# Gathering each expert's tokens as feature columns, with one exponential and paired closing products

## The chip, the cores and the metric

The kernel runs on one core of a Trainium2 chip. The metric is device microseconds of one execution. Before the change three runs took 1212.89, 1213.0 and 1215.32 us; their median is 1213.0 us. A separate profiled execution of the same kernel took 1215.39 us, of which 1213.3 us lie between its first and its last instruction (its span).

## The reference, cut to what matters

One residual layer on a sequence of 256 tokens of 2048 features: a gated mixer, then a mixture of 16 experts of which every token uses two, then a final normalization. The part the change touches is the router and the way the tokens of an expert reach its products:

```python
probs = jax.nn.softmax((xf @ router_w).astype(jnp.float32), axis=-1)
sel = (probs + router_b.astype(jnp.float32)).reshape(n, N_GROUPS, EXPERTS_PER_GROUP)
group_score = jnp.sum(lax.top_k(sel, TOP_K)[0], axis=-1)
grp = jnp.argmax(group_score, axis=-1).astype(jnp.int32)
...
idx = grp[:, None] * EXPERTS_PER_GROUP + loc.astype(jnp.int32)
...
def expert_block(args):
    xblk, e = args
    hid = jax.nn.silu(xblk @ w_gate[e]) * (xblk @ w_up[e])
    return hid @ w_down[e]
```

Everything is float32. The three weight matrices of an expert have 2048 x 1024 elements each, so an expert is 25.17 MB and all sixteen are 403 MB, each read once.

## The kernel before

The kernel is written by hand, engine by engine, with semaphores; each engine's order is the order of the code. It has two stages. In the mixer stage (to about 288 us) the weights `a_w_in` and `a_w_out` are split into a high and a low half and multiplied. In the expert stage the kernel walks over *items*: an item is up to 64 tokens (`TOK`) of one expert. Here there are 16 items, one per expert; item 0 is written out apart, items 1 to 13 are unrolled, item 14 is in a loop and item 15 is `last`.

An item on TensorE (function `item`, from L1259) has twelve units of 2 MB of weights each: eight of gate and up (`gate_or_up`, L1268) and four of down (L1338). Between the units stand small products: `scatter` (L1240) adds the result of the item before into the token rows, L1304 turns the placement matrix, L1324 turns the hidden activations, and two steps fetch the tokens of the *next* item. Those two steps are what changes:

- `gather` (L1222): `pick`, a 0/1 matrix of 64 columns (times the token's inverse norm), is the stationary operand, and half of the features of `x` stream past it, 512 columns at a time. The result is token rows in banks 6 and 7 of PSUM, the accumulators.
- The rows are copied to `x_row` in SBUF (ScalarE at L609, L611 and L622 for the first half of the features, VectorE at L957 for the second), and `transpose_rows` (L1231) turns them four blocks at a time, with a stride of four elements. `take_half` (L894) multiplies them by the gain into `xg_a` and `xg_b`, which the gate and up products use as stationary operand.

For item 0 the first half of the features is gathered in two pieces (`gather_half` L1207, `transpose_half` L1215, `take_features` L900), right behind the router; the second half is gathered inside item 0, behind units 1 and 2.

The router ahead of it is one chain: logits, maximum (L843), shift (L845), two exponentials with accumulated sums (L606), reciprocal (L848), selection scores (L850), ten small VectorE instructions to `assigned` (L874), the rank products on TensorE (L1194 to L1197), ranks in SBUF (L881), `pick` (L884). TensorE fills the time with products on the identity (`keep_warm`, L1018).

Weights arrive through SyncE's queue in the order of use. Item 0's first eleven units are loaded during the mixer stage and the router. Every later load waits (`step_done`, L411, L413, L379, L387) until TensorE has finished the unit whose buffer it overwrites; there are five buffers of 4 MB (`QUADS`). From item 2 on a load is 4 MB, two units; those of item 1 are 2 MB, the first of them two of 1 MB. `step_done` counts units over all items, so each load is tied to one unit of an earlier item.

After the last item the results are scattered by `scatter_first_half` (L1366) between the last down units (L1350), then scaled by the final norm and stored.

Of the kernel before, what the change touches and what calls it, by code (L numbers as in the profile page):

```python
# [15 lines left out]
def hybrid_trunk_kernel(nc, x_in, norm_mix_g, norm_ffn_g, final_g, a_w_in, a_v_gain, a_w_s, a_b_s,  # L16
# [38 lines left out]
    with ExitStack() as ctx:  # L55
# [20 lines left out]
        x_row = y[:, 0, :]  # L76
        squares = y[:, :, :].rearrange("p a c -> p (a c)")
        xg_a = sb("xg_a", [P, KD // 2, TOK])
# [107 lines left out]
        first_rows_gathered = sem("first_rows_gathered")  # L186
        first_rows_ready = sem("first_rows_ready")
        first_rows_transposed = sem("first_rows_transposed")
# [41 lines left out]
        row_a_ready = sem("row_a_ready")  # L230
        row_b_ready = sem("row_b_ready")
        row_transposed = sem("row_transposed")
# [255 lines left out]
        def _(pool):  # L488
# [25 lines left out]
            nc.gpsimd.tensor_copy(tok_of[:, :], tok_i[:, :]).then_inc(consts_ready, 1)  # L514
            nc.gpsimd.tensor_copy(e_idx[:, 0, :], e_i[:, :]).then_inc(consts_ready, 1)
# [10 lines left out]
        def _(act):  # L526
# [88 lines left out]
            def item(i, first=False, last=False):  # L615
# [4 lines left out]
                if not last:  # L620
                    act.wait_ge(gathered, i * 2 + 3)
                    nc.scalar.copy(x_row, bank[6][:, :]).then_inc(row_a_ready, 1)  # L622

# [52 lines left out]
        def _(dve):  # L676
# [155 lines left out]
            for b in range(NB):  # L832
# [6 lines left out]
            dve.wait_ge(consts_ready, 8)  # L839
# [3 lines left out]
            link(V.tensor_reduce(red[:, :, 0:1], bank[1][:, 0:NB * E].rearrange("p (b e) -> p b e", b=NB), AX.X,  # L843
                                 ALU.max))
            V.scalar_tensor_tensor(out=red[:, :, 1], in0=red[:, :, 0], scalar=-1.0, in1=rinv[:, 4:6],  # L845
                                   op0=ALU.mult, op1=ALU.mult).then_inc(shift_ready, 1)
            dve.wait_ge(exp_done, NB)
            link(V.reciprocal(red[:, :, 3:4], red[:, :, 2:3]))  # L848
            for b in range(NB):
                V.scalar_tensor_tensor(out=sel[:, b * GROUPS:(b + 1) * GROUPS, :].rearrange("p g k -> p (g k)"),  # L850
                                       in0=expd[:, b, :], scalar=red[:, b, 3:4], in1=rb[:, 0, :],
                                       op0=ALU.mult, op1=ALU.add).then_inc(chain, 1)
# [30 lines left out]
            for b in range(NB):  # L883
                last = V.tensor_scalar(pick[:, b, :], tok_of[:, 0:TOK], rank_of[:, b, 0:1], rinv[:, 4 + b:5 + b],  # L884
                                       ALU.is_equal, ALU.mult)
            last.then_inc(pick_ready, 1)

            def take_half(n, g):

                dve.wait_ge(row_transposed, 2 * n + (g + 1))  # L890

                dst = (xg_a, xg_b)[g][:, :, :].rearrange("p (h s) t -> p s h t", h=2)
                gain = row_gain[:, 8 * g:8 * g + 8].rearrange("p (h s) -> p s h", h=2)
                V.tensor_tensor(dst, bank[6 + g][:, :].rearrange("p (s h t) -> p s h t", s=4, h=2),  # L894
                                gain.unsqueeze(3).to_broadcast([P, 4, 2, TOK]), ALU.mult).then_inc(xg_ready, 1)

# [8 lines left out]
            for n in range(2, SEQ // TOK):  # L906
                link(V.scalar_tensor_tensor(out=extra[:, 0, :], in0=count, scalar=n * TOK + 0.5,
                                            in1=extra[:, 0, :], op0=ALU.is_gt, op1=ALU.add))
            link(V.tensor_tensor_scan(upto[:, 0, :], ones_row[:, :], extra[:, 0, :], 0.0, ALU.mult, ALU.add))
            V.tensor_scalar(before_last[:, :], upto[:, 0, E - 1:E], E - 2.0, None, ALU.add).then_inc(count_ready, 1)  # L910

            link(V.tensor_tensor(wsel[:, :, :], expd[:, :, :], assigned[:, :, :], ALU.mult))
# [4 lines left out]
            dve.wait_ge(first_rows_transposed, 1)  # L917
            take_features(0)
            dve.wait_ge(row_transposed, 1)
            take_features(1)  # L920
# [32 lines left out]
            def take_second_row(n):  # L953

                dve.wait_ge(gathered, n * 2 + 2)
                dve.wait_ge(row_transposed, n * 2 + 1)
                V.tensor_copy(x_row, bank[7][:, :]).then_inc(row_b_ready, 1)  # L957

            def item(i, first=False, last=False):
# [26 lines left out]
                else:  # L986
                    take_second_row(i + 1)
# [3 lines left out]
            take_second_row(0)  # L991
            take_half(0, 1)
# [17 lines left out]
        def _(pe):  # L1010
# [189 lines left out]
            def columns_of(cols, h):  # L1200
# [156 lines left out]
            for i in range(1, PLAIN):  # L1357
                item(i)
# [47 lines left out]
```

## Time and profile before

| what | value |
|---|---|
| median of three runs | 1213.0 us |
| profiled execution, device time | 1215.39 us |
| its span | 1213.3 us |
| TensorE (PE) busy | 1149.5 us, 95% |
| VectorE (DVE) busy | 372.2 us, 31% |
| ScalarE (ACT) busy | 110.3 us, 9% |
| chain that ended last | PE 64%, DMA 34% |
| read from HBM | 457.87 MB |
| mean granted TensorE clock | 0.989 |

### The profile page before, as it was taken

To read this page: it belongs to the slowest core of one execution; us is meant where nothing else is said; L and a number is where in the kernel's file an instruction comes from. 1 tells how busy PE (TensorE), PEld (TensorE's weight loads), DVE (VectorE), ACT (ScalarE), POOL (GpSimd) and SP (SyncE) were. 2 spreads that over 40 slices of the span, in tenths; PEclk is the share of its full clock that TensorE was granted. 3 is DMA by queue.
4 is the path that set the end of the run, shared out by engine and by line. 5 is a ranking of instruction groups with operands and counts; after the bars stand their busy time and mean duration, and the time that the engine had idled before them with its cause. 6 is when DMAs were issued, how large, how long until landed. Compare 5 with 4: busy or idle time off the path is not lost.

```text
span 1213.3 us, 12030 instructions
## 1 busy us (share of the span) xinstructions
PE 1149.5 (95%) x5203; PEld 524.5 (43%) x5203; DVE 372.2 (31%) x562; ACT 110.3 (9%) x187; POOL 6.6 (1%) x24
## 2 busy tenths in 40 slices
PE   9999999999999999999989898989889898989996
PEld 7888877887333333333323232323232333332321
DVE  7867788776122111111211111111111111111112
ACT  1303002012010000000000000000000100000003
POOL 0100000000000000000000000000000000000000
PEclk9999999999999999999999999999999999999998
DMA  9956544598999999999999999999999999999995
GB/s 356 351 177 209 181 172 162 203 404 334 368 429 434 429 432 431 430 431 432 432 432 432 431 431 431 432 432 431 431 431 432 432 432 431 432 431 428 425 417 225
DMA packets 36447, 460.70 MB, mean 380 GB/s; under 512 B 4376, under 2 KB 5936, under 8 KB 21680
## 3 DMA queue, kind: packets, MB, share of 16 engines
q1 hardware_dynamic: 36352, 459.97, 91.1%
q8 instruction: 41, 0.67, 0.2%
q14 instruction: 6, 0.05, 0.0%
q10 hardware_dynamic: 48, 0.01, 0.0%
HBM read 457.87 MB, written 2.10 MB: 379 GB/s over the span
## 4 chain that ended last, share of the span: by engine, by line
PE 64%; DMA 34%; DVE 1%; ACT 1%; issue 0%; ACTq 0%; SPq 0%; POOL 0%; POOLq 0%; DVEq 0%
PE bank L1268 23%; DMA blocks<-in_moe_w_gate 13%; DMA blocks<-in_moe_w_up 10%; PE bank L1338 9%; DMA late<-in_moe_w_up 5%; DMA blocks<-in_moe_w_down 4%; PE kept L1056 4%; PE kept L1058 4%; PE kept L1057 4%; PE bank L1056 3%; PE bank L1058 3%; PE bank L1057 3%; PE kept L1240 3%; PE kept L1222 2%; PE bank L1081 2%; DMA late<-in_moe_w_gate 2%
## 5 line engine op out<-in xcount | busy, mean ns | idle before, releaser
L1268 PE MATMUL bank<-blocks,xg_a 128*64 128x512 f32 x832 | 197.7, 619 | 21.7 <-DMA blocks<-in_moe_w_gate 20.2
L948 DVE TENSOR_TENSOR acc<-acc,kept 128x512 f32<-128x512 f32 x120 | 77.1, 684 | 453.2 <-PE kept L1240 453.2
L1338 PE MATMUL bank<-blocks,sil 128*64 128x512 f32 x800 | 176.4, 595 | 9.9 <-DMA blocks<-in_moe_w_down 9.9
L1268 PE MATMUL bank<-blocks,xg_b 128*64 128x512 f32 x752 | 166.5, 594 | 4.3 <-DMA blocks<-in_moe_w_up 2.9
L1268 PEld LDWEIGHTS bank<-blocks,xg_a 128*64 128x64 f32 x832 | 59.9, 141 | 153.2 <-issue 144.6
L705 DVE TENSOR_TENSOR w_lo<-blocks,w_hi 128x1024 fp32r<-128x1024 f32 x96 | 118.5, 1234 | 3.2
L1338 PEld LDWEIGHTS bank<-blocks,sil 128*64 128x64 f32 x800 | 55.7, 137 | 121.1 <-issue 102.5
L1268 PEld LDWEIGHTS bank<-blocks,xg_b 128*64 128x64 f32 x752 | 52.5, 137 | 115.6 <-issue 101.2
L975 DVE TENSOR_TENSOR sil<-sil,bank 128x512 f32<-128x512 f32 x16 | 11.0, 687 | 250.5 <-PE bank L1268 250.5
L698 DVE CAST w_hi<-blocks 128x1024 fp32r<-128x1024 f32 x96 | 66.6, 694 | 57.4 <-PE kept L1058 30.4
L1240 PE MATMUL kept<-y,back 64*128 64x512 f32 x240 | 67.7, 641 | 0.0
L1268 PE MATMUL bank<-late,xg_b 128*64 128x512 f32 x272 | 60.4, 595 | 2.2 <-DMA late<-in_moe_w_gate 1.8
L1222 PE MATMUL kept<-x,pick 128*64 128x512 f32 x248 | 59.3, 598 | 0.0
L1268 PE MATMUL bank<-late,xg_a 128*64 128x512 f32 x192 | 45.2, 614 | 5.6 <-DMA late<-in_moe_w_gate 5.3
L617 ACT ACTIVATE sil<-bank 128x512 f32<-128x512 f32 x16 | 9.6, 597 | 431.6 <-PE bank L1268 431.6
L1240 PEld LDWEIGHTS kept<-y,back 64*128 64x128 f32 x240 | 18.1, 184 | 48.7 <-issue 48.7
L1056 PE MATMUL kept<-w_hi,act_second 128*128 128x512 f32 x96 | 38.3, 399 | 0.0
L1056 PE MATMUL kept<-w_hi,act_first 128*128 128x512 f32 x96 | 38.2, 397 | 0.0
L1056 PE MATMUL bank<-w_hi,act_second 128*128 128x512 f32 x96 | 37.7, 393 | 0.1
L1268 PEld LDWEIGHTS bank<-late,xg_b 128*64 128x64 f32 x272 | 18.9, 137 | 42.9 <-issue 36.0
L1058 PE MATMUL kept<-w_hi,act_second 128*128 128x512 f32 x96 | 37.4, 390 | 0.0
L1058 PE MATMUL kept<-w_hi,act_first 128*128 128x512 f32 x96 | 37.4, 390 | 0.0
(211 smaller groups left out, 932.4 us busy)
## 6 DMA issues: line engine op xcount, KB each, us to landing
blocks<-in_moe_w_down SPq DMA_DIRECT2D x21, 4096.0 KB, 39.7
blocks<-in_moe_w_up SPq DMA_DIRECT2D x20, 4096.0 KB, 40.0
blocks<-in_moe_w_gate SPq DMA_DIRECT2D x19, 4096.0 KB, 40.2
blocks<-in_a_w_in SPq DMA_DIRECT2D x31, 1024.0 KB, 6.1
late<-in_moe_w_gate SPq DMA_DIRECT2D x6, 4096.0 KB, 33.3
late<-in_moe_w_up SPq DMA_DIRECT2D x6, 4096.0 KB, 40.4
blocks<-in_moe_w_gate SPq DMA_DIRECT2D x11, 2048.0 KB, 13.0
blocks<-in_moe_w_down SPq DMA_DIRECT2D x11, 2048.0 KB, 12.8
```

Source lines behind the costliest of these rows:

```text
L698: V.tensor_copy(w_hi[:, k % 2, :], raw).then_inc(hi_split, 1)
L705: V.tensor_tensor(w_lo[:, k % 2, :], raw, w_hi[:, k % 2, :].bitcast(f32), ALU.subtract)\
L948: V.tensor_tensor(acc[:, b, cols], acc[:, b, cols], bank[5 + j % 3][:, :], ALU.add)\
L975: V.tensor_tensor(hid[:, :], sil[:, :], bank[1][:, :], ALU.mult).then_inc(hid_ready, 1)
L1056: T.matmul(dst, hi, wh, start=(k == 0), stop=False)
L1057: T.matmul(dst, hi, wl, start=False, stop=False)
L1058: last = T.matmul(dst, lo, wh, start=False, stop=(k == KD - 1))
L1081: last = T.matmul(bank[2 * c + b][:, :], left(k)[:, 0, b * P:(b + 1) * P], right[:, k % 2, c * BANK:(c + 1) * BANK], start=(k == 0 and lef ...
L1222: last = T.matmul(bank[6 + jj][h * TOK:(h + 1) * TOK, :], pick[:, b, :], columns_of(x[:, b, jj * PIECE:(jj + 1) * PIECE], h), start=(b == ...
L1240: T.matmul(bank[5 + j % 3][:, :], back[h * TOK:(h + 1) * TOK, b * P:(b + 1) * P], y[h * TOK:(h + 1) * TOK, jj, :], start=True, stop=True). ...
L1268: ins = T.matmul(bank[unit // 2 % 2][c * TOK:(c + 1) * TOK, :], xg(unit // 4 * 8 + unit % 2 * 4 + s), weights[:, s * F + c * BANK:s * F + ...
L1338: ins = T.matmul(bank[2 + c // 2][at:at + TOK, :], hidden, weights[:, s * D + c * BANK:s * D + (c + 1) * BANK], start=(j == 0 and s == 0), ...
```

## The change

Four edits.

1. The tokens are gathered as columns. The stationary operand is now a 128 x 128 block of `x` itself, every eighth feature (stride of eight elements), and `pick` streams past it (64 columns). Eight strides times two token blocks give sixteen products per half of the features. The result already has features on the partitions, so the row copies and the transpositions go, and with them five semaphores. `take_half` and `take_features` read PSUM directly. For item 0 the whole first half is gathered right behind the router; the second half goes to bank 5, behind unit 1.
2. `pick` of item 0 is made straight from the ranks in PSUM, compared with `tok_far` (token number plus 1024, a new constant made on GpSimd); the ranks in SBUF follow behind it. On VectorE the features are taken ahead of parts of the table arithmetic.
3. The router uses one exponential over both token blocks, with the shift and the scale applied by two VectorE instructions ahead of it and the sum taken by a VectorE reduction behind it. The scores are multiplied by that sum instead of divided.
4. TensorE reads the number of items behind the unrolled items instead of ahead of item 0. In the closing part the third scatter product stands behind the third down unit, beside the fourth.

```diff
-            for b in range(NB):
-                nc.scalar.activation(expd[:, b, :], bank[1][:, b * E:(b + 1) * E], ACT.Exp, scale=rinv[:, 4 + b:5 + b],
-                                     bias=red[:, b, 1:2], accum_out=red[:, b, 2:3]).then_inc(exp_done, 1)
-            act.wait_ge(first_rows_gathered, 1)
-            nc.scalar.copy(x_row[0:TOK, :], bank[6][0:TOK, :]).then_inc(first_rows_ready, 1)
-            act.wait_ge(gathered, 1)
-            nc.scalar.copy(x_row[TOK:P, :], bank[5][TOK:P, :]).then_inc(row_a_ready, 1)
+            nc.scalar.activation(expd[:, :, :], expd[:, :, :], ACT.Exp).then_inc(exp_done, 1)
...
+            link(V.tensor_tensor(expd[:, :, :], logits, red[:, :, 0:1].to_broadcast([P, NB, E]), ALU.subtract))
+            V.tensor_tensor(expd[:, :, :], expd[:, :, :], rinv[:, 4:6].unsqueeze(2).to_broadcast([P, NB, E]), ALU.mult)             .then_inc(shift_ready, 1)
+            dve.wait_ge(exp_done, 1)
+            link(V.tensor_reduce(red[:, :, 2:3], expd[:, :, :], AX.X, ALU.add))
...
+            for b in range(NB):
+                last = V.tensor_scalar(pick[:, b, :], tok_far[:, :], bank[2][:, b * E:b * E + 1], rinv[:, 4 + b:5 + b],
+                                       ALU.is_equal, ALU.mult)
+            last.then_inc(pick_ready, 1)
...
+            def gather_features(dst, jj, steps):
+
+                for n, s in enumerate(steps):
+                    for b in range(NB):
+                        last = T.matmul(dst[:, n * TOK:(n + 1) * TOK], every(8, x[:, b, jj * PIECE:(jj + 1) * PIECE], s),
+                                        pick[:, b, :], start=(b == 0), stop=(b == NB - 1))
                 return last
-
-            def transpose_half(h):
...
-            def transpose_rows(n, jj):
-
-                pe.wait_ge((row_a_ready, row_b_ready)[jj], n + 1)
-                for s in range(4):
-                    last = T.transpose(bank[6 + jj][:, s * P:(s + 1) * P], every(4, x_row, s), ident[:, :])
-                last.then_inc(row_transposed, 1)
...
+            gather_features(bank[7], 0, range(4)).then_inc(first_half_gathered, 1)
+            gather_features(bank[6], 0, range(4, 8)).then_inc(gathered, 1)
...
                     if first and unit == 1:
-                        gather(1)
-                    if first and unit == 2:
-                        transpose_rows(0, 1)
+                        gather_features(bank[5], 1, range(8)).then_inc(gathered, 1)
...
-                    gather(0)
+                    gather_features(bank[6], 0, range(8)).then_inc(gathered, 1)
...
-                    gather(1)
-                    transpose_rows(i + 1, 0)
+                    gather_features(bank[7], 1, range(8)).then_inc(gathered, 1)
...
-            for n in range(3):
-                scatter_first_half(n)
+            scatter_first_half(0)
+            scatter_first_half(1)
             last_down(last_item, GU + 2)
+            scatter_first_half(2)
```

TensorE between the rank products and unit 1 of item 0, before (`kept` is a PSUM bank from 4 to 7, `bank` one from 0 to 3):

```order
L1018 MATMUL kept<-ident 128x128 x4
L1207 MATMUL kept<-x,pick 64x512 [waits pick_ready]
L1207 MATMUL kept<-x,pick 64x512 x3
L1215 MATMUL kept<-ident,y 128x64 [waits first_rows_ready]
L1215 MATMUL kept<-ident,y 128x64 x3
L1215 MATMUL kept<-ident,y 128x64 [waits row_a_ready]
L1215 MATMUL kept<-ident,y 128x64 x3
L1257 TENSOR_LOAD before_last [waits count_ready]
L1257 ISA x2
L1268 MATMUL bank<-blocks,xg_a 64x512 [waits single_loaded0,first_features_ready]
L1268 MATMUL bank<-blocks,xg_a 64x512 x7
L1268 MATMUL bank<-blocks,xg_a 64x512 [waits single_loaded1,xg_ready]
```

The same place now, on to the gather behind unit 1 and the start of unit 2:

```order
L999 MATMUL kept<-ident 128x128 x4
L1185 MATMUL kept<-pick,x 128x64 [waits pick_ready]
L1185 MATMUL kept<-pick,x 128x64 x15
L1216 MATMUL bank<-blocks,xg_a 64x512 [waits single_loaded0,first_features_ready]
L1216 MATMUL bank<-blocks,xg_a 64x512 x7
L1216 MATMUL bank<-blocks,xg_a 64x512 [waits single_loaded1,xg_ready]
L1216 MATMUL bank<-blocks,xg_a 64x512 x7
L1185 MATMUL kept<-pick,x 128x64 x16
L1216 MATMUL bank<-blocks,xg_a 64x512 [waits single_loaded2]
```

Four products and eight transpositions with two waits on ScalarE's copies, and the reading of the number of items, have become sixteen products with one wait. Behind unit 1 stand sixteen products where four stood, and behind unit 2 nothing.

TensorE from unit 7 of item 0 to the first down unit (`sil` holds the hidden activations), which is repeated in every item but the last, before:

```order
L1268 MATMUL bank<-late,xg_b 64x512 x7
L1222 MATMUL kept<-x,pick 64x512 x4
L1231 MATMUL kept<-ident,y 128x128 [waits row_a_ready]
L1231 MATMUL kept<-ident,y 128x128 x3
L1324 MATMUL kept<-ident,sil 128x128 [waits hid_ready]
L1324 MATMUL kept<-ident,sil 128x128 x3
L1231 MATMUL kept<-ident,y 128x128 [waits row_b_ready]
L1231 MATMUL kept<-ident,y 128x128 x3
L1338 MATMUL bank<-late,sil 64x512 [waits single_loaded8,hid_t_ready]
```

And now:

```order
L1216 MATMUL bank<-late,xg_b 64x512 x7
L1185 MATMUL kept<-pick,x 128x64 x16
L1269 MATMUL kept<-ident,sil 128x128 [waits hid_ready]
L1269 MATMUL kept<-ident,sil 128x128 x3
L1281 MATMUL bank<-late,sil 64x512 [waits single_loaded8,hid_t_ready]
```

The two groups of row transpositions are gone; nothing stands any more between the hidden transpositions and the down units, which wait for ScalarE's copy of them. The gather ahead of unit 6 changes likewise, from four products to sixteen.

TensorE in the closing part, before (L1350 is a down unit of the last item, L1366 a scatter product):

```order
L1366 MATMUL bank<-y,back 128x512 [waits y_ready]
L1366 MATMUL bank<-y,back 128x512 x2
L1350 MATMUL bank<-blocks,sil 64x512 [waits quad_loaded4]
L1350 MATMUL bank<-blocks,sil 64x512 x7
L1375 REGISTER_ALU
L1366 MATMUL bank<-y,back 128x512 [waits acc_added]
L1350 MATMUL bank<-blocks,sil 64x512 [waits last_half_loaded5]
```

And now:

```order
L1311 MATMUL bank<-y,back 128x512 [waits y_ready]
L1311 MATMUL bank<-y,back 128x512
L1293 MATMUL bank<-blocks,sil 64x512 [waits quad_loaded4]
L1293 MATMUL bank<-blocks,sil 64x512 x7
L1311 MATMUL bank<-y,back 128x512
L1321 REGISTER_ALU
L1311 MATMUL bank<-y,back 128x512 [waits acc_added]
L1293 MATMUL bank<-blocks,sil 64x512 [waits last_half_loaded5]
```

The four scatter products stand two and two instead of three and one.

## Rows read from the trace of the kernel before

**Rows 1.** Page, part 2: GB/s of all DMA in 40 slices of the span.

```profile
GB/s 356 351 177 209 181 172 162 203 404 334 368 429 434 429 432 431 430 431 432 432 432 432 431 431 431 432 432 431 431 431 432 432 432 431 432 431 428 425 417 225
```

**Rows 2.** Chain that ended last, items 0 and 1: start us, us, what.

```profile
301.28 8.78 PE bank L1268 x32
310.07 1.72 PE kept L1222 x8
...
315.22 0.68 PE kept L1231 x4
...
326.71 1.87 PE kept L1222 x8
...
335.45 1.72 PE kept L1222 x8
...
339.44 13.88 PE bank L1338 x64
353.32 3.43 PE bank L1268 x16
356.75 1.06 PE kept L1240 x4
...
379.13 1.87 PE kept L1222 x8
...
387.87 1.72 PE kept L1222 x8
...
391.79 13.88 PE bank L1338 x64
405.67 3.43 PE bank L1268 x16
```

**Rows 3.** Timeline of SyncE's queue, 300 to 420 us: start, us, line, tiles, count.

```profile
304.21 0.33 SPq L411 DMA_DIRECT2D blocks<-in_moe_w_gate  x1
...
398.85 0.33 SPq L387 DMA_DIRECT2D blocks<-in_moe_w_up  x1
```

**Rows 4.** DMA issues, 314:317 and 398:400 us: KB, us from issue to landing.

```profile
blocks<-in_moe_w_down SPq DMA_DIRECT2D x1, 2048.0 KB, 9.6
...
blocks<-in_moe_w_up SPq DMA_DIRECT2D x1, 4096.0 KB, 15.6
```

**Rows 5.** A stretch: engines' busy us and counts, then granted clock, DMA share, GB/s.

```profile
304.00:305.00 1.00, 1.00 (x6) 0.45 (x4) 0.90 (x4) 0.00 (x0) 0.00 (x0) 0.50 0.19 82
```

**Rows 6.** Timeline of the router, 278 to 312 us: start, us, engine, line, tiles, shapes.

```profile
291.39 0.19 DVE L843 TENSOR_REDUCE red<-bank 128x2 f32<-128x32 f32 x1 [1.33 <-PE bank L1187]
...
291.90 0.36 ACT L606 ACTIVATE expd<-bank,red,rinv 128x16 f32<-128x16 f32 x1
...
292.94 0.38 DVE L850 SCALAR_TENSOR_TENSOR sel<-expd,red,rb 128x16 f32<-128x16 f32 x2
...
297.09 0.20 PEld L1207 LDWEIGHTS kept<-x,pick 128*64 128x64 f32 x4
```

**Rows 7.** Timelines of PEld (290.5:295.5) and PE (287.45:288.2): stationary blocks of 128 columns.

```profile
290.64 0.52 PEld L1187 LDWEIGHTS bank<-fold,rw 128*128 128x128 f32 x4 [0.97 <-ACT rw L603]
291.08 4.55 PEld L1018 LDWEIGHTS kept<-ident 128*128 128x128 f32 x40
...
287.28 1.00 PE L1042 MATMUL kept<-ident,x 128*128 128x128 f32 x7
```

**Rows 8.** Line L1042: duration ns min/median/max, first and last start.

```profile
L1042 PEld LDWEIGHTS kept<-ident,x x32: 196/211/218, 261.9 to 287.9; 128*128 128x128 f32 x32
L1042 PE MATMUL kept<-ident,x x32: 270/284/370, 262.1 to 288.0; 128*128 128x128 f32 x32
```

**Rows 9.** Chain that ended last, closing part, and TensorE's timeline at item 15.

```profile
1191.66 1.98 PE bank L1366 x6
...
1197.23 1.05 PE bank L1366 x2
...
1142.83 3.65 PE L1268 MATMUL bank<-blocks,xg_a 128*64 128x512 f32 x16 [0.84 <-DMA blocks<-in_moe_w_gate]
```

More of the change, by code:

```diff
@@ L619, in item @@
                 nc.scalar.copy(back[:, :], bank[5][:, 0:SEQ]).then_inc(back_ready, 1)
-                if not last:
-                    act.wait_ge(gathered, i * 2 + 3)
-                    nc.scalar.copy(x_row, bank[6][:, :]).then_inc(row_a_ready, 1)
                 act.wait_ge(hid_transposed, i + 1)
@@ L880, in _, with take_second_features @@
             dve.wait_ge(ranks_done, 1)
+            for b in range(NB):
+                last = V.tensor_scalar(pick[:, b, :], tok_far[:, :], bank[2][:, b * E:b * E + 1], rinv[:, 4 + b:5 + b],
+                                       ALU.is_equal, ALU.mult)
+            last.then_inc(pick_ready, 1)
             link(V.tensor_scalar(rank_of[:, :, 0:E], bank[2][:, 0:NB * E].rearrange("p (b e) -> p b e", b=NB),
                                  -FAR, None, ALU.add))
[L883 to L886, printed above, removed]
             def take_half(n, g):
[L890 to L895, printed above, removed]
+                dve.wait_ge(gathered, 2 * n + (g + 1))
+                V.tensor_tensor((xg_a, xg_b)[g][:, :, :], bank[6 + g][:, :].rearrange("p (s t) -> p s t", s=8),
+                                row_gain[:, 8 * g:8 * g + 8].unsqueeze(2).to_broadcast([P, 8, TOK]), ALU.mult)\
+                 .then_inc(xg_ready, 1)
+            def take_second_features():
+                dve.wait_ge(gathered, 2)
+                V.tensor_tensor(xg_b[:, :, :], bank[5][:, :].rearrange("p (s t) -> p s t", s=8),
+                                row_gain[:, 8:16].unsqueeze(2).to_broadcast([P, 8, TOK]), ALU.mult).then_inc(xg_ready, 1)
             def take_features(h):
@@ L1198, in _ @@
             last.then_inc(ranks_done, 1)
-            def columns_of(cols, h):
-                return cols.rearrange("p (n h s) -> p n h s", h=2, s=4)[:, :, h, :]
-            def gather_half(h):
-                for b in range(NB):
-                    last = T.matmul(bank[6 - h][h * TOK:(h + 1) * TOK, :], pick[:, b, :], columns_of(x[:, b, 0:PIECE], h),
-                                    start=(b == 0), stop=(b == NB - 1))
-                return last
-            def transpose_half(h):
-                rows = slice(h * TOK, (h + 1) * TOK)
-                for s in range(4):
-                    last = T.transpose(bank[7 - h][:, s * TOK:(s + 1) * TOK], every(4, x_row[rows, :], s), ident[rows, rows])
-                return last
-            def gather(jj):
-                for b in range(NB):
-                    for h in range(2):
-                        last = T.matmul(bank[6 + jj][h * TOK:(h + 1) * TOK, :], pick[:, b, :],
-                                        columns_of(x[:, b, jj * PIECE:(jj + 1) * PIECE], h),
-                                        start=(b == 0), stop=(b == NB - 1))
-                last.then_inc(gathered, 1)
-            def transpose_rows(n, jj):
-                pe.wait_ge((row_a_ready, row_b_ready)[jj], n + 1)
-                for s in range(4):
-                    last = T.transpose(bank[6 + jj][:, s * P:(s + 1) * P], every(4, x_row, s), ident[:, :])
-                last.then_inc(row_transposed, 1)
+            def gather_features(dst, jj, steps):
[3 more added lines that the diff above has]
+                                        pick[:, b, :], start=(b == 0), stop=(b == NB - 1))
+                return last
             def scatter(added_before, parts):
@@ L1325, in item @@
                 ins.then_inc(hid_transposed, 1)
-                if not last:
-                    transpose_rows(i + 1, 1)
                 pe.wait_ge(hid_t_ready, i + 1)
@@ L1358, in _ @@
                 item(i)
+            pe.wait_ge(count_ready, 1)
+            last_item = pe.value_load(before_last[0:1, 0:1], min_val=E - 2, max_val=MAX_ITEMS - 2) + 1
             with pe.Fori(PLAIN, last_item) as i:
```

46 lines of the change are left out of this document (12 added, 34 removed).

## The prediction

> **What bounds the kernel now.** I read the page's transfer rate first: from the twelfth slice of 40 it stands at 428 to 434 GB/s to near the end, and only in slices nine to eleven (243 to 334 us) does it read 404, 334 and 368 [rows 1]. An item's weights are 25.17 MB, so at 432 GB/s an item costs the transfers 58.3 us. The chain of waits comes next. TensorE needs 405.67 - 353.32 = 52.35 us for item 1 [rows 2], less than the transfers; so it eats up the eleven preloaded units and then waits for weights. The transfers set the end, once they run without a gap. What a change is worth is therefore whether the transfers lose or gain time early, while TensorE still decides when a buffer comes free, plus what it does behind the last load.
>
> The third view is SyncE's queue. A 2 MB load issued at 315.25 us into a nearly empty queue landed after 9.6 us. Its own share at full rate is 2.10 MB / 432 = 4.86 us, so 4.74 us is the way there and back. A 4 MB load thus needs 9.71 + 4.74 = 14.45 us if nothing stands before it. The one issued at 398.85 us, tied to item 1's tenth unit, took 15.6 us [rows 3, 4]: only 1.15 us of other work was queued ahead of it. If that issue comes more than 1.15 us later, the transfers stand idle, and nothing later gives the time back.
>
> **The new gather.** Each of its products loads a 128-column block of x at a stride of eight and streams 64 columns past it. Sixteen products are 32 records. What does one cost? Products with only 16 moving columns stand four records in 0.52 us, so the load sets the pace there; 40 records on the identity, contiguous, take 4.55 us, 0.114 each [rows 7]. Blocks of x at a stride of four (transpositions) follow each other by (1.00 - 0.28) / 6 = 0.12 us [rows 7, 8]. No row has a stride of eight. I take the nearest, 0.12, which makes G = 32 x 0.12 = 3.84 us for half of the features. Bounds: 0.114 (G = 3.65) and one strided load unhidden, 0.211 (G = 6.75) [rows 8].
>
> The Trainium skill ("SBUF — State Buffer", Door 1, on 16-byte cachelines) says that an access which crosses to a new 16-byte line pays. With float32 a stride of four and one of eight both use a line per element, so by that rule both cost the same, G = 3.84; no run here shows the stride of eight.
>
> **Part by part, as shifts of TensorE's work against before.**
>
> *Router.* Before, from the end of the maximum (291.39 + 0.19) to the scores at 292.94: 1.36 us. Now two VectorE instructions, one exponential and a sum, at 0.19, 0.19, 0.36 and 0.19 with five handovers of 0.03: 1.08 us, so 0.28 less [rows 6]. Making pick from PSUM leaves out one instruction of about 0.2 us, of which the identity products hide about half. The gather then starts 0.4 us earlier, at 297.09 - 0.41 = 296.68.
>
> *First step.* Before it starts at 301.28 [rows 2]. Now at 296.68 + 3.84 + 0.03 = 300.55; taking the first quarter's features lies beside the second eight products. Shift -0.73.
>
> *Clock.* Item 0's first 32 records took 8.78 us; 64 down records take 13.88, so 32 take 6.94 [rows 2]. The granted clock was 0.50 there, 1.2 GHz [rows 5], after TensorE had waited for row copies and done transpositions. Those waits are gone: -1.84. If the clock falls all the same, this returns.
>
> *Item 0's fetching.* Before: 1.72 (310.07), 0.68 (315.22), 1.87 (326.71), 1.72 (335.45), then 339.44 - 337.17 = 2.27 to the down units: 8.26 us [rows 2]. Now three gathers, 0.15 for a change of shape, and a tail of 1.33 in which TensorE turns the hidden activations (0.65) and waits for ScalarE's copy (0.68), which the row transpositions used to cover: 3 x 3.84 + 1.48 = 13.00. Shift +4.74.
>
> *Item 1 and later.* Before: 1.87 + 1.72 + (391.79 - 389.59) = 5.79 us [rows 2]. Now 2 x 3.84 + 1.48 = 9.16. Shift +3.37 per item; an item becomes 55.72 us, still below 58.3.
>
> *At the issue of 398.85 us:* -0.73 - 1.84 + 4.74 + 3.37 = +5.54, in general 6G - 17.50. Less the 1.15 of queued work, the transfers end 4.39 us later. Each later item adds 3.37 to the shift, but before the queue also grew by 58.3 - 52.35 = 5.9 us per item, so no later issue decides. Earlier issues have a smaller shift (+2.2 to the end of item 0), which leaves less than this even without slack.
>
> *Closing part.* Three scatters took 1.98 us, the fourth 1.05; a pair side by side takes 1.06 [rows 2, 9]. Two pairs: 3.03 - 2.12 = 0.9 less. The chain goes through TensorE there, so I charge no wait for the last loads; one would take back at most the 0.9.
>
> *Nothing:* the later reading of the item count stands before item 14, where TensorE waits for weights; without that wait it would cost about 1 us. ScalarE's and VectorE's copies lay beside TensorE.
>
> **Sum:** +4.39 - 0.9 = +3.5 us. On the profiled execution 1215.39 becomes 1218.9; that execution lay 2.4 us above the median, so on the median I predict 1216.5 us.
>
> **The rivals.**
>
> *The gather is cheaper or the queue deeper.* At G = 3.65 the sum is 4.40 - 1.15 - 0.9 = +2.3; with 2 us more of queued work than the landing time tells it is +1.5. For it: the 9.6 us is one load. Time 1211 to 1215.4, not to be told from before. Chance 0.26.
>
> *The earlier start decides, faster.* The refill issued at 304.21 us would go at 300.55 + 1.72 + 0.2 = 302.5, 1.7 us earlier, into the hole where the rate fell to 82 GB/s [rows 3, 5]. If the transfers keep that lead and only the closing part is added, 1213.0 - 1.7 - 0.9 = 1210.4; with the clock's stretch wholly gained, 1209.9. It decides if 6G - 17.50 is below 1.15, so G below 3.11, 0.097 per record, or if the queue holds 5.5 us at 398.85. Against it: no load row is under 0.11. Chance 0.14.
>
> *TensorE becomes the bound.* Item 15 started at 1142.83 [rows 9]. TensorE alone would now reach it at 296.71 + G + (43.42 + 3G) + 14 x (48.04 + 2G) = 1012.7 + 32G: 1135.6 at G = 3.84, against the transfers' 1142.83 + 4.39 = 1147.2. So 11.6 us in 14 items, 0.83 each, is all the room. It decides from G = 4.29, 0.134 per record. Place: the gathers, at a stride of eight slower than at four; or the clock falling behind the thin gather and the wait for ScalarE, at 1.84 in every item: 1135.6 + 25.8 = 1161.4, so +17.6 and 1230.6 us. With the load unhidden, G = 6.75: 1228.7, so +85 and 1298 us. For it: the shift costs little room. Against: four-strided blocks keep 0.12, and no row shows the clock down behind row transpositions in items 0 and 1, whose down units take 13.88 us each [rows 2]. Chance 0.12, of which 0.03 for the unhidden load.
>
> The Trainium skill ("TensorE: Matmul & The Clock Gate", The mechanism) says that a weight load overlaps running products only when the row group differs; here all are full height. By that rule the last time would hold. The identity products disagree: load and 128 moving columns together come every 0.114 us [rows 7].
>
> **How the numbers follow.** Forecast (1215 to 1220) 0.48, then 0.26, 0.14, 0.12. Runs of this kernel spread so that 0.2%, 2.4 us, is about what can be told from no change: 1210.6 to 1215.4 is "same". The forecast's 0.48 is slower but for 0.05; the cheap gather is the same but for 0.01; of the early start 0.12 is faster, 0.02 the same; TensorE's bound is slower. Faster 0.13, same 0.32, slower 0.55. The range 1211 to 1228 leaves out most of the early start and the dearest of the TensorE cases; the forecast's own is 1215 to 1220.
>
> **What would show it.** Gather records 0.12 us apart, 3.8 us per half of the features. First step near 300.5 with the clock at 1.00 through 306. Item 1 about 55.7 us long. The load tied to item 1's tenth unit issued about 5.5 us later and landing after about 14.5 us, with a dip of the rate before it. Longer items than 58 us, or a rate that never dips between 340 and 420 us, make the prediction wrong; so does a first-unit refill that pulls every later load ahead.

## The result and the profile after

The changed kernel takes 1404.01 us, the median of four runs (1401.72 to 1405.09); the kernel before took 1213.66 us beside it. The ratio is 1.156, with an interval of 1.155 to 1.158. The forecast was 1216.5 us with a range of 1211 to 1228. The sign was right and the size was far off: 190 us instead of 3.5.

The page of the kernel after: from part 2 the granted clock and the transfer rate in 40 slices, from part 4 the shares of the chain, and from part 5 the gather's weight loads (busy us, mean ns of one, idle time before them).

```profile
PEclk9999999998898989898888889897979797979799
...
GB/s 362 291 201 186 180 152 225 373 303 298 290 369 284 433 311 423 316 428 312 427 316 426 317 424 315 420 327 393 344 375 370 349 388 330 360 238 368 429 415 79
...
PE 98%; ACT 1%; DVE 0%; issue 0%; ACTq 0%; POOL 0%; POOLq 0%
...
L1185 PEld LDWEIGHTS kept<-pick,x 128*128 128x128 f32 x1024 | 246.8, 335 | 13.0 <-issue 13.0
```

Before, the rate stood at 428 to 434 GB/s from the twelfth slice to near the end [rows 1]; now it swings between 238 and 433 up to the last slice, and 98% of the chain is TensorE. The rival "TensorE becomes the bound" is what happened. The weight load of a gather record lasts 335 ns, where the transpositions that priced it lasted 211 [rows 8].

The chain that ended last, items 0, 1 and the start of 2 (start us, us, engine, line and count); it answers to [rows 2]. The row of L611 is from the same chain, between 360 and 364 us.

```profile
297.23 7.64 PE kept L1185 x32
304.87 8.22 PE bank L1216 x32
313.09 7.83 PE kept L1185 x32
...
362.10 0.59 ACT sil L611
...
405.44 7.63 PE kept L1185 x32
413.07 8.73 PE bank L1216 x32
421.80 7.82 PE kept L1185 x32
...
431.15 16.82 PE bank L1281 x64
...
473.79 7.63 PE kept L1185 x32
```

From one first gather to the next an item takes 473.79 - 405.44 = 68.35 us; items longer than 58 were one of the prediction's own signs of being wrong. Half the features cost 7.63 to 7.83 us (0.238 to 0.245 a record). Two other pieces grew as well: the two units behind the first gather, 8.73 us for 32 records, and the 64 down records, 16.82 where they took 13.88 [rows 2]. The windows tell why (length, busy us and count of PE, PEld, VectorE, ScalarE and GpSimd, then granted clock, DMA share, GB/s):

```profile
301.00:309.00 8.00, 8.00 (x31) 5.01 (x32) 4.33 (x18) 1.28 (x1) 0.00 (x0) 0.61 0.46 184
...
340.00:344.00 4.00, 4.00 (x18) 4.00 (x19) 0.00 (x0) 0.00 (x0) 0.00 (x0) 0.67 1.04 446
344.00:348.00 4.00, 4.00 (x13) 1.42 (x14) 0.00 (x0) 0.00 (x0) 0.00 (x0) 0.50 0.79 340
...
364.00:368.00 4.00, 4.00 (x12) 1.04 (x10) 0.00 (x0) 0.00 (x0) 0.00 (x0) 0.50 0.00 0
```

The granted clock falls while TensorE is in the gather (0.67 from 340 to 344 us) and stands at 0.50, 1.2 GHz, when the products behind it begin; TensorE was busy all the while. Ahead of the down units it waits for ScalarE's copy (L611), the tail that the prediction put at 0.68 us. From 364 to 368 us the transfers even rest (0 GB/s), since the buffers come free too late. The load tied to item 1's tenth unit, issued at 398.85 us before [rows 3], is issued here at 441.15 (SyncE's queue):

```profile
441.15 0.33 SPq L382 DMA_DIRECT2D blocks<-in_moe_w_up  x1
```

### The profile page after: what moved, and what is told of

It is laid out like the page before. It is cut to its first block, busy times and chain, and to the rows that moved or that the text cites. A ratio compares the mean times of both kernels' runs of the same rounds, so it can differ in the third digit from the quotient of the medians.

```text
span 1402.0 us, 13252 instructions
## 1 busy us (share of the span) xinstructions
PE 1378.8 (98%) x5839; PEld 748.5 (53%) x5839; DVE 361.3 (26%) x547; ACT 99.8 (7%) x167; POOL 8.1 (1%) x25
## 4 chain that ended last, share of the span: by engine, by line
PE 98%; ACT 1%; DVE 0%; issue 0%; ACTq 0%; POOL 0%; POOLq 0%
PE bank L1216 34%; PE bank L1281 18%; PE kept L1185 18%; PE kept L1195 5%; PE kept L1037 3%; PE kept L1039 3%; PE kept L1038 3%; PE bank L1037 3%; PE bank L1039 3%; PE bank L1038 3%; PE bank L1062 2%; PE bank L1293 1%; PE kept L1269 1%; PE kept L999 1%; ACT sil L611 1%; PE bank L1103 0%
## 5 line engine op out<-in xcount | busy, mean ns | idle before, releaser
L1185 PEld LDWEIGHTS kept<-pick,x 128*128 128x128 f32 x1024 | 246.8, 335 | 13.0 <-issue 13.0
L1185 PE MATMUL kept<-pick,x 128*128 128x64 f32 x1024 | 251.1, 420 | 0.0
L1281 PE MATMUL bank<-blocks,sil 128*64 128x512 f32 x800 | 209.1, 687 | 8.2 <-ACT sil L611 8.2
L1216 PE MATMUL bank<-blocks,xg_a 128*64 128x512 f32 x832 | 191.8, 604 | 0.0
L1216 PE MATMUL bank<-blocks,xg_b 128*64 128x512 f32 x752 | 185.3, 648 | 0.0
L1281 PEld LDWEIGHTS bank<-blocks,sil 128*64 128x64 f32 x800 | 63.5, 158 | 147.7 <-issue 135.8
L1216 PE MATMUL bank<-late,xg_b 128*64 128x512 f32 x272 | 67.0, 648 | 0.0
L1281 PE MATMUL bank<-late,sil 128*64 128x512 f32 x144 | 40.5, 725 | 2.0 <-ACT sil L611 2.0
L1037 PE MATMUL kept<-w_hi,act_second 128*128 128x512 f32 x96 | 38.3, 398 | 0.0
L1037 PE MATMUL kept<-w_hi,act_first 128*128 128x512 f32 x96 | 38.2, 397 | 0.0
```

The lines of the kernel that those rows point to most:

```text
L1037: T.matmul(dst, hi, wh, start=(k == 0), stop=False)
L1185: last = T.matmul(dst[:, n * TOK:(n + 1) * TOK], every(8, x[:, b, jj * PIECE:(jj + 1) * PIECE], s), pick[:, b, :], start=(b == 0), stop=(b ...
L1216: ins = T.matmul(bank[unit // 2 % 2][c * TOK:(c + 1) * TOK, :], xg(unit // 4 * 8 + unit % 2 * 4 + s), weights[:, s * F + c * BANK:s * F + ...
L1281: ins = T.matmul(bank[2 + c // 2][at:at + TOK, :], hidden, weights[:, s * D + c * BANK:s * D + (c + 1) * BANK], start=(j == 0 and s == 0), ...
```

## The experiments

Two things are to be told apart: the price of a record, and the fall of the clock. A third question is whether the rest of the sum was right. Ratios are against runs of the kernel before on the same chip, whose medians lay at 1213.6 and 1213.77 us.

### The rest of the sum: a contiguous gather

```diff
-  last = T.matmul(dst[:, n * TOK:(n + 1) * TOK], every(8, x[:, b, jj * PIECE:(jj + 1) * PIECE], s),
+  last = T.matmul(dst[:, n * TOK:(n + 1) * TOK], x[:, b, jj * PIECE + s * P:jj * PIECE + (s + 1) * P],
                   pick[:, b, :], start=(b == 0), stop=(b == NB - 1))
```

> The changed kernel with one change: the gathered blocks of x are 128 neighbouring features instead of every eighth one (the features then meet the wrong weight rows; the amount of work is the same). Theory 1, the stride makes the loads dear: gather records 0.111 to 0.114 us apart instead of 0.238, half of the features in 3.6 us instead of 7.6 to 7.8. Then if the clock also stays up, an item is about 55.3 us, the transfers decide again, and by the prediction's slack sum (6G - 17.5 - 1.15 - 0.9 at G = 3.6) the time is about 1216 us. If the clock still falls behind a gather that streams 64 columns per load, an item is 58 to 60 us and the time 1235 to 1255 us. Rival, loads of any 128-column block in this product are dear (two passes, thin streaming): spacing stays 0.2 us or more and the time near 1404 us.

It took 1216.88 us, ratio 1.0026 (1.0017 to 1.0035): 3.1 us slower (2.1 to 4.2 by its interval). Its chain, the load tied to item 1's tenth unit in SyncE's queue, and its row of weight loads:

```profile
296.87 3.52 PE kept L1185 x32
300.39 7.02 PE bank L1216 x32
...
340.82 13.95 PE bank L1281 x64
...
380.58 3.52 PE kept L1185 x32
...
403.15 0.33 SPq L382 DMA_DIRECT2D blocks<-in_moe_w_up  x1
...
L1185 PEld LDWEIGHTS kept<-pick,x 128*128 128x128 f32 x1024 | 116.8, 192 | 13.0 <-issue 13.0
```

At 0.11 a record most of the rest of the prediction comes out: the first step at 300.39 (forecast 300.55), no fall of the clock (it averages 0.995), the down units at 13.95, and an item of 55.20 us, since the same gather of item 0 stands at 325.38 in this chain (the formula 48.04 + 2G gives 55.3 with the measured 3.52 and 3.71). The tenth-unit load goes out 4.3 us behind the 398.85 of [rows 3], and 6G - 17.50 gives 4.2 with the measured halves, three of 3.52 and three of 3.71 or 3.72; less 1.15 and 0.9 that makes +2.2 us, at the lower end of the interval. The stride alone makes the other 187 us: no other line differs from the changed kernel.

### Is it the step from four to eight? Strides of four and two

```diff
-  every(8, x[:, b, jj * PIECE:(jj + 1) * PIECE], s)
+  every(4, x[:, b, jj * PIECE + s // 4 * BANK:jj * PIECE + (s // 4 + 1) * BANK], s % 4)      # stride four
+  every(2, x[:, b, jj * PIECE + s // 2 * 256:jj * PIECE + (s // 2 + 1) * 256], s % 2)        # stride two
```

> The changed kernel with blocks of x at a stride of four instead of eight (features in another order than the weights, same work). Theory 1, the price follows the distance between elements, so that the step of the prediction failed in going from four to eight: 0.12 to 0.13 us per record as in the transpositions, 3.8 to 4.2 us per half of the features, 1217 to 1225 us unless the clock falls (then up to 1260). Rival, the price of a strided load is the same at four and eight, but a product loads dearer than a transposition: 0.238 us, 1400 to 1405 us as in the changed kernel.

> The changed kernel with blocks of x at a stride of two (features in another order than the weights, same work). Two elements share a 16-byte line. Theory: the load costs as a contiguous one, 0.111 us per record, an item 55.2 us and the time 1216 to 1218 us as with neighbouring features. Rival, the price rises with every step of the stride: 0.15 to 0.2 us per record, half of the features in 4.8 to 6.4 us, 1235 to 1320 us.

Stride four took 1396.35 us, ratio 1.1495 (1.1478 to 1.1513); stride two 1219.11 us, ratio 1.0042 (1.0027 to 1.0058). The weight loads of L1185 at stride four, and at stride two:

```profile
L1185 PEld LDWEIGHTS kept<-pick,x 128*128 128x128 f32 x1024 | 241.4, 329 | 13.0 <-issue 13.0
```

```profile
L1185 PEld LDWEIGHTS kept<-pick,x 128*128 128x128 f32 x1024 | 123.1, 196 | 13.0 <-issue 13.0
```

The loads last 329 and 335 ns at strides four and eight, 196 at two and 192 contiguous. So the theory that the step from four to eight is what costs falls, and so do the 1235 to 1320 us of a price that rises from stride two on. The times lie just outside what was expected for them, 1400 to 1405 us at stride four by the rival and 1216 to 1218 at stride two. The error was not to read a stride of eight from one of four; the load of a product at stride four already lasts 329 ns, where that of a transposition at stride four lasts 211 [rows 8].

### The clock: the picks streamed twice

```diff
-  last = T.matmul(dst[:, n * TOK:(n + 1) * TOK], every(8, x[:, b, jj * PIECE:(jj + 1) * PIECE], s),
-                  pick[:, b, :], start=(b == 0), stop=(b == NB - 1))
+  m = 1 if n * TOK + 2 * TOK > BANK else 2
+  last = T.matmul(dst[:, n * TOK:(n + m) * TOK].rearrange("p (m t) -> p m t", m=m),
+                  every(8, x[:, b, jj * PIECE:(jj + 1) * PIECE], s),
+                  pick[:, b:b + 1, :].to_broadcast([P, m, TOK]), start=(b == 0), stop=(b == NB - 1))
```

> The changed kernel, but each gather product streams the 64 picked columns twice (128 columns, the second copy lands in the next slot and is overwritten there; the result is the same). Loads stay as they are. Theory 1, the clock falls because TensorE streams little between these loads: with twice the streaming it stays at 1.00 behind the gathers, units 6 and 7 come back from 8.9 to 6.9 us and the down units from 16.8 to 13.9, an item from 68.3 to about 63.4 us, the time to about 1330 us; gather spacing stays 0.238 us. Rival, the clock falls for the wait and the transpositions behind the gather or for the loads themselves: 68.3 us and 1404 us as before.

At least seven of eight products now stream 128 columns (`m` is 2). The kernel took 1330.25 us, ratio 1.0958 (1.0941 to 1.0975): 73.8 us less than the changed kernel, although TensorE does more. The chain of item 0 and the start of item 1's gather, and a window:

```profile
333.53 7.55 PE kept L1186 x32
341.08 7.02 PE bank L1219 x32
...
357.04 13.95 PE bank L1284 x64
...
396.81 7.55 PE kept L1186 x32
...
340.00:348.00 8.00, 8.00 (x37) 3.15 (x36) 0.00 (x0) 0.00 (x0) 0.00 (x0) 1.00 0.79 299
```

The records come as slowly as before (7.55 us), but the clock stays at 1.00, the units behind the gather take 7.02 us and the down units 13.95. TensorE's wait for ScalarE's copy is still there, so that wait alone doesn't bring the clock down. What differs is the gather: the clock fell with 64 columns behind each strided load, and stayed up with 128 here and with 64 behind a contiguous load in the run above. An item is 396.81 - 333.53 = 63.28 us, some 5 less than in the changed kernel; 15 items make some 75, and 73.8 were measured. The remaining 1330.25 - 1216.88 = 113.4 us are the loads' own.

### Why a transposition was the wrong neighbour: two measuring stretches

```diff
-            keep_warm(4, 20)
+            keep_warm(4, 8)
+            for st in (1, 2, 3, 4, 8, 16):
+                for b in range(NB):
+                    for s in range(2):
+                        T.matmul(bank[4][:, 0:TOK], x[:, b, :][:, s:s + 127 * st + 1:st], ident[:, 0:TOK], start=True, stop=True)
+            keep_warm(4, 8)
+            for st in (1, 2, 3, 4, 8, 16):
+                for b in range(NB):
+                    for s in range(4):
+                        T.transpose(bank[4][:, 0:P], x[:, b, :][:, s:s + 127 * st + 1:st], ident[:, :])
+            keep_warm(4, 8)
```

> The kernel before with a measuring stretch in place of the twenty identity products behind the logits (its time is longer by the stretch and says nothing). Products that stream 64 columns and transpositions that stream 128, each with a stationary 128-column block of x at strides of 1, 2, 3, 4, 8 and 16 elements. Theory, what is dear is a product's load that finds one element per 16-byte line: products 0.111 us per record at stride 1, about 0.235 at 4, 8 and 16; transpositions 0.11 at 1 and 0.12 at 4, 8 and 16. By the rule of the Trainium skill, page SBUF, State Buffer, section Door 1, two elements per line are enough, so stride 2 costs as stride 1. Rival, the distance counts: each step from 2 to 16 is dearer than the one before, and transpositions at 8 cost about 0.2.

Each stride is eight records. Rows of PEld's timeline, one for each stride, which starts with the first load of that stride (start us, us; the count leaves out the last loads of the eight): products at strides 1, 2, 3, 4, 8 and 16, then transpositions at 4, 8 and 16, and the identity products behind them.

```profile
292.81 0.86 PEld L1194 LDWEIGHTS kept<-ident,x 128*128 128x128 f32 x7
293.70 0.90 PEld L1194 LDWEIGHTS kept<-ident,x 128*128 128x128 f32 x7
294.65 1.29 PEld L1194 LDWEIGHTS kept<-ident,x 128*128 128x128 f32 x7
296.02 1.72 PEld L1194 LDWEIGHTS kept<-ident,x 128*128 128x128 f32 x7
297.88 1.76 PEld L1194 LDWEIGHTS kept<-ident,x 128*128 128x128 f32 x7
299.79 1.62 PEld L1194 LDWEIGHTS kept<-ident,x 128*128 128x128 f32 x7
...
308.13 0.81 PEld L1199 LDWEIGHTS kept<-ident,x 128*128 128x128 f32 x6
309.09 0.76 PEld L1199 LDWEIGHTS kept<-ident,x 128*128 128x128 f32 x6
310.00 0.87 PEld L1199 LDWEIGHTS kept<-ident,x 128*128 128x128 f32 x7
310.90 0.31 PEld L1018 LDWEIGHTS kept<-ident 128*128 128x128 f32 x2
```

The distance between starts over eight gives a record's price. Products: (293.70 - 292.81) / 8 = 0.111 us at stride one, 0.119 at two, 0.171 at three, (297.88 - 296.02) / 8 = 0.233 at four and (299.79 - 297.88) / 8 = 0.239 at eight. Transpositions: (309.09 - 308.13) / 8 = 0.120 at four, 0.114 at eight, 0.113 at sixteen. The stride doubles a product's load and hardly touches a transposition's. The expected prices at four and eight held; a product's sixteen is a little cheaper, 0.218 instead of 0.235, and three, for which nothing was expected, lies between two and four. The rival falls: the price doesn't rise with every step, and transpositions at eight don't cost 0.2.

The Trainium skill ("SBUF — State Buffer", Door 1) says that elements in the same 16-byte line come at full rate and that two of them per line are enough. For products the trace agrees: nearly free at stride two, dear at four and eight with one element per line. For transpositions it doesn't: with one element per line too they take 0.120 and 0.114 us. Counted in such lines, strides two, three and four touch 64, 96 and 128 of them, and 0.119, 0.171 and 0.233 us are 1.86, 1.78 and 1.82 ns a line.

The other stretch asks about the type and the number of moving columns. It stands ahead of the last product of the in-projection; eight products for each setting, on one tile seen as fp32r, float32 or bfloat16.

```diff
...
+            odd = (KD - 1) % 2
+            for kind, scale, at in ((f32r, 1, 0), (f32, 1, 0), (bf16, 2, 1)):
+                wts, mov = (t[:, odd, :].bitcast(kind) for t in (w_hi, w_lo))
+                for st in (1, 4, 8):
+                    for n in range(8):
+                        a = at + n % 4 * (scale if kind is bf16 else 1)
+                        T.matmul(bank[4][:, 0:TOK], wts[:, a:a + 127 * st * scale + 1:st * scale], mov[:, at:at + 63 * scale + 1:scale], start=True, stop=True)
+            wts = w_hi[:, odd, :].bitcast(f32)
+            mov = w_lo[:, odd, :].bitcast(f32)
+            for st, cols in ((8, 16), (8, 128), (8, 256), (1, 256)):
+                for n in range(8):
+                    T.matmul(bank[4][:, 0:cols], wts[:, n % 4:n % 4 + 127 * st + 1:st], mov[:, 0:cols], start=True, stop=True)
```

> The kernel before with a measuring stretch ahead of the last in-projection product (its results go to a free bank and are not used): blocks of one tile loaded as weights at strides 1, 4 and 8 with 64 moving columns, once as fp32r, once as float32, once as bfloat16 (the same byte distances), eight records each; then float32 at stride 8 with 16, 128 and 256 moving columns, and at stride 1 with 256. What is open is why a product's strided load costs twice a transposition's. Theory A: a float32 product takes its weight block twice, a transposition, an fp32r and a bfloat16 product once. Then fp32r and bfloat16 records at strides 4 and 8 come every 0.12 us or less, float32 ones every 0.235. Theory B: every product pays the whole price, whatever its type. Then fp32r, and bfloat16, come every 0.235 us too. Both expect that the pace at stride 8 hangs on the load alone: the same 0.235 to 0.24 with 16, 64 and 128 columns; with 256 contiguous columns I estimate 0.21 to 0.22 (twice 0.11), so 256 columns at stride 8 should come in the same 0.24 as 64. The time of the whole, some 10 to 20 us above before, says nothing.

PEld's timeline again, each row from the first load of a setting: fp32r at strides 1 and 8; float32 at 1 and 4; bfloat16 at a distance of 32 bytes (one load of the setting before is in its row); float32 at stride 8 with 16, 128 and 256 columns; contiguous with 256. Then three windows, of float32 contiguous, at stride 8 with 128 columns, and at stride 8 with 256.

```profile
288.71 0.97 PEld L1175 LDWEIGHTS kept<-w_lo,w_hi 128*128 128x128 f32 x8
...
291.46 1.76 PEld L1175 LDWEIGHTS kept<-w_lo,w_hi 128*128 128x128 f32 x7
293.36 3.30 PEld L1175 LDWEIGHTS kept<-w_lo,w_hi 128*128 128x128 f32 x15
296.75 3.60 PEld L1175 LDWEIGHTS kept<-w_lo,w_hi 128*128 128x128 f32 x15
...
305.19 0.54 PEld L1175 LDWEIGHTS kept<-w_lo,w_hi 128*128 128x128 bf16 x7
305.75 3.65 PEld L1180 LDWEIGHTS kept<-w_lo,w_hi 128*128 128x128 f32 x15
309.55 3.70 PEld L1180 LDWEIGHTS kept<-w_lo,w_hi 128*128 128x128 f32 x15
313.38 3.66 PEld L1180 LDWEIGHTS kept<-w_lo,w_hi 128*128 128x128 f32 x15
317.19 3.23 PEld L1180 LDWEIGHTS kept<-w_lo,w_hi 128*128 128x128 f32 x15
...
294.10:296.70 2.60, 2.60 (x14) 2.60 (x13) 0.00 (x0) 0.00 (x0) 0.00 (x0) 0.50 0.00 0
...
310.20:313.00 2.80, 2.80 (x13) 2.80 (x13) 0.00 (x0) 0.00 (x0) 0.00 (x0) 0.50 0.00 0
313.70:316.90 3.20, 3.20 (x14) 3.20 (x15) 0.00 (x0) 0.00 (x0) 0.00 (x0) 1.00 0.00 0
```

fp32r costs what float32 costs per record: (293.36 - 291.46) / 8 = 0.238 at stride eight. Theory A, that only a float32 product takes its block twice, falls for fp32r. bfloat16 comes every 0.062 us (305.75 - 305.19 = 0.56 us for nine), so B, the whole price for every type, falls too. What the two agreed on holds: 16, 128 and 256 columns come at 0.238, 0.239 and 0.238 (16 records each), so at stride eight the load alone sets the pace, and a transposition's lower price doesn't come from its 128 columns. Behind a contiguous load 256 columns need 0.216 a record, as estimated, although a down unit streams 512 behind 64 loaded columns in 13.95 / 64 = 0.218; no run settles why. Why a transposition's four-byte load is spared the doubling stays open too; the rows show only that it is.

### The other edits without the gather, the pairs alone, and a delay

```diff
 # kernel before, with every edit but the new gather (one exponential, pick from PSUM, count read later, pairs)
 # kernel before, with only this
-            for n in range(3):
-                scatter_first_half(n)
+            scatter_first_half(0)
+            scatter_first_half(1)
             last_down(last_item, GU + 2)
+            scatter_first_half(2)
 # kernel before, with identity products behind unit 3 of item 0
+                    keep_warm(4, 24)
```

> The kernel before with every edit but the new gather: one exponential, pick straight from PSUM, the item count read behind the unrolled items, scatters in two pairs. Rows are copied and transposed as before. Theory 1 (terms of the prediction): router 0.28 and pick 0.1 earlier, 0.25 from the item count, closing part 0.9 less, in all 0.9 to 1.6 us faster, 1211.9 to 1212.8 us. Rival: the two extra VectorE steps cost what the second exponential saved and the closing part waits for its last loads, no change (1213.4 to 1214 us).

> The kernel before with the closing scatters in two pairs and nothing else. The prediction's term: 3.03 us for three and one become 2.12, so 0.9 us faster, about 1212.9 us against 1213.8. Rival: the third down unit then starts before its weights have landed and the pair gives nothing, 1213.8 us.

> The kernel before with 24 extra identity products (48 records of 0.114 us, 5.5 us) on TensorE behind unit 3 of item 0, and nothing else. It tests the prediction's rule that TensorE time lost early reaches the end less the work queued at the tightest load (1.15 us): theory 1218.0 to 1218.3 us (4.3 to 4.5 us slower). Rival, the queue holds enough to cover it, since TensorE waits for weights from item 6 on: no change, 1213.8 us. Rival, no slack at all: 5.5 us slower, 1219.3 us.

The edits without the gather took 1211.08 us, ratio 0.9975 (0.9964 to 0.9986): 2.7 us less than before (1.7 to 4.4), more than the 0.9 to 1.6 expected, and faster than both kernels. (The earlier place of the features on VectorE hangs on the new gather and isn't in that run.) The pairs alone took 1212.89, ratio 0.9995 (0.9986 to 1.0004), which can't be told from no change, nor from the 0.9 us expected. The delay took 1218.96, ratio 1.0046 (1.0031 to 1.0062). Rows of the edits' run (SyncE's queue, then the closing chain), of the pairs' (SyncE's queue), and of the delay's (chain, SyncE's queue, a window):

```profile
396.59 0.33 SPq L388 DMA_DIRECT2D blocks<-in_moe_w_up  x1
...
1188.50 1.13 PE bank L1365 x4
...
1193.21 1.06 PE bank L1365 x4
```

```profile
397.79 0.33 SPq L387 DMA_DIRECT2D blocks<-in_moe_w_up  x1
```

```profile
318.16 5.55 PE kept L1018 x48
...
403.24 0.33 SPq L387 DMA_DIRECT2D blocks<-in_moe_w_up  x1
...
300.00:306.00 6.00, 5.63 (x29) 2.90 (x31) 4.58 (x16) 1.88 (x3) 0.00 (x0) 1.00 0.90 347
```

The two pairs cost 2.19 us where the scatters cost 1.98 + 1.05 [rows 9]: 0.84 less, as forecast. The load that decides goes out 2.26 us before the 398.85 of [rows 3], but about half of that is not the edits': the run with the pairs alone, whose code there is that of before, issues it at 397.79, 1.06 us earlier than [rows 3], with the granted clock at 1.00 from 300 to 306 us, where the profiled execution of before had 0.72. Against that run the edits gain 1.20 us, and the delay's 403.24 is 5.45 us later. The delay of 5.55 us costs 5.4 us at the end (3.8 to 7.5 by its interval), nearly one for one. That interval also holds the 4.4 which the 1.15 us of slack would leave, so this run doesn't settle the slack.

## Why the prediction was wrong, point by point

The prediction let the transfers set the end and the gather shift them by a few microseconds. In the changed kernel TensorE sets the end, because one term of the sum, the price of a gather record, was put at half of what it is, and the clock fell with it. That both forecast and result are slower is no confirmation: the time came by another path.

- *The price of a gather record.* This is the step that failed: "I take the nearest, 0.12". The nearest row by shape and distance was a transposition; the new instruction is a product, and the record of a product with a strided load costs twice that. Measured: 0.238 to 0.245, so G is 7.63 to 7.83 us instead of 3.84, above even the bound of 6.75. That bound took a transposition's whole load of 211 ns as the worst a load could be, but the product's lasts 335 ns.
- *What hangs on the rule of the Trainium skill ("SBUF — State Buffer", Door 1).* That strides four and eight cost the same held (0.233 and 0.239), and it gave the error its cover: the rule compares strides, and the prediction read a size from it together with a row of another operation.
- *The rival "TensorE becomes the bound"* named the place, the point from which it decides (0.134 a record) and the working 1012.7 + 32G. With 7.65 us, the mean of the run with doubled picks, that is 1257.5, which is 114.7 over 1142.83 [rows 9]; less 0.9, that is 1213.77 + 113.8 = 1327.6 us, and that run took 1330.25. It got a chance of 0.12, of which 0.03 for the price of the load, on the ground that four-strided blocks keep 0.12 us, which was the same mistake once more.
- *The clock.* The rival priced it at 1.84 us per item, as a thing that may come on top. It comes with the gather in every item, at about 5 us: units 8.73 against 7.02, down units 16.82 against 13.95, 0.34 for turning the hidden activations, and 0.08 for each half of the features. The argument against it, that no row showed a fall behind row transpositions, spoke of steps that the change takes out.
- *"Clock: -1.84" in item 0.* The clock fell (0.61 from 301 to 309 us) and the first 32 records took 8.22 us, so all but 0.56 of the gain returned. It was also partly a gain over the one execution that was profiled: in the run with the delay, whose code there is that of before, the mean clock from 300 to 306 us is 1.00.
- *Router, first step, fetching, shift.* The gather started at 297.23 us (its first load at 296.96) against a forecast of 296.68. At the contiguous price they hold: that run gives 300.39 for the first step, 55.20 for an item and +3.1 us, where the terms make 300.2, 55.3 and +2.2 with its measured halves. The +2.2 rests on 1.84 for a clock that was already up in the runs with the pairs and with the delay, and on 1.15 of slack that no run settles, so that its nearness to +3.1 is partly luck.
- *The weight load and the row groups.* The rule of the Trainium skill ("TensorE: Matmul & The Clock Gate", The mechanism) that a weight load overlaps running products only when the row group differs would have the load lie open between the products. The trace disagrees: with 16, 128 or 256 columns behind a strided load the record still takes 0.238 to 0.239, so the columns lie beside the load. So the rival with the unhidden load came near in its size (0.211 a record) and had the wrong reason: the load was not unhidden; it was longer than what it hides behind.
- *Closing pairs.* Right: 1.13 + 1.06 us in the changed kernel too. *The later reading of the item count* cost nothing that the edits' run could show.

The 190 us are thus: some 113 for strided loads, 74 for the clock behind them, 3 for the rest. That rest is itself a difference: the contiguous run with all edits takes 1216.88 - 1211.08 = 5.8 us more than the edits alone, so the gather by columns costs some 6 us even at its cheapest, and the other edits gain 2.7.

## What to carry to other kernels

Price a strided weight load by a row of the same operation, product by product and transposition by transposition; where no row has it, the load of another operation is no upper bound (here the price was twice the neighbour's), and a range of one or two per cent isn't earned. When the moving side is short, look behind the new stretch for the clock too, as TensorE read 98% busy here and was granted half its clock in stretches of every item. An edit that belongs to a bundle is worth timing alone: everything but the gather was worth 2.7 us.

## What the runs showed of the hardware

- A 128-column float32 weight load in a product costs 0.111 us contiguous and 0.239 at a stride of eight; a transposition's costs 0.114 at eight. A stride of sixteen is a little cheaper in products again, 0.218 (the identity products behind it start at 301.53 us), which the count of lines doesn't explain; the granted clock was 0.50 there, so its price at full clock isn't shown.
- The strided load doesn't follow the clock. At 0.50 contiguous float32 records come every (296.75 - 293.36) / 16 = 0.212 us, twice the 0.111 at full clock; at stride eight with 128 columns they come every 0.239 at 0.50, and every 0.238 with 256 columns at 1.00. The loss from the fallen clock is therefore nearly all in the contiguous work behind the gather; the gather itself loses 0.08 us per half.
- bfloat16 weights at the same 32 bytes of distance come every 0.062 us, a quarter of the four-byte price, at a granted clock of 0.50.
